# Spreading modulation rows with TensorE out of SBUF, and fewer VectorE steps in the choice of experts

## The chip, the cores and the metric

One core of one Trainium2 chip runs the whole program, both layers, in fp32. Time is device time of one launch, in microseconds; lower is better. Several runs are given by their median. One further execution was recorded by the hardware profiler, and all rows below are from it.

## The reference

Two post-norm layers over 384 tokens of 1024 columns: one tile of 128 context tokens and two tiles of 128 latent tokens (tiles 0, 1, 2). Cut to what matters here:

```python
shift1, scale1, gate1, shift2, scale2, gate2 = split(silu(cond) @ w_mod + b_mod, 6)   # one row for context, one for latents
h = x * (1 + scale1) + shift1
y = concat(attention(h), retention(h), diff_attention(h)) @ w_out
x = layer_norm(ALPHA * x + gate1 * y) * ln1_w + ln1_b
h = x * (1 + scale2) + shift2
g = argmax(h @ router_group)              # one of 4 groups
e = top_k((h @ router_expert)[g], 2)      # two of its 8 experts
x = layer_norm(ALPHA * x + gate2 * moe(h, g, e)) * ln2_w + ln2_b
```

The rows gate1, scale2, shift2 and gate2 multiply or add along the columns, the same for every token of a tile. An elementwise instruction needs them in all 128 partitions, so a row has to be spread over partitions first.

## The kernel before, in words

Each engine has its own instruction stream, written out by hand; semaphores tie them together. The streams of weights are units of 1 MB, loaded by the queue of SyncE (SP) in one fixed order (L910) into 21 places of SBUF, 13 of a ring and 8 of an arena. A load waits until its place has been released by the last instruction that used it, and all later loads stand behind it.

A layer goes through four stages.

- The front: input projection, attention, retention. Between the steps of the retention, TensorE computes the late blocks of the modulation (w_mod, L998), as fillers: block 1 holds gate1 and shift2, block 2 holds scale2 and gate2. A finished block stands in SBUF as `modrow_l`, with row k (context, latents) of column group g in partition 32g+k. `ret_out` (L1129) is the last step of the retention, and `add_up` on VectorE follows it.
- The output projection, with w_out in four units: `out_local` (L1234) takes the channels of the attention, `mix_T` (L1222) turns the other mixers, ScalarE copies them (L1829), and `out_rest` (L1242) adds their channels. The third tile goes last; after its part of a unit that unit's place is free. `wout_used` counts that, and `y_ready` says that a tile's rows are complete.
- The choice of experts, tile by tile: `mixed_rows` on VectorE forms ALPHA x + gate1 y, the moments and the modulated row h2 (L2116 to L2136); `rows_turn` (L1258) turns it, ScalarE copies it (L1840), `rows_logits` (L1267) gives 36 logits, `choose` (L2159 to L2182) picks a group and two experts in a chain of dependent VectorE steps, and the semaphore `chosen` releases rank products (L1277, L1280) and then `first_rows` (L1298), the gather of the first pair's tokens. Between them stand `fill` products (L1292), a fixed number of dummy products.
- The experts, in 16 pairs: `hidden` (L1365) twice a pair, `down` (L1389), with gather and scatter by indirect DMA on GpSimd (POOL). Then `final_sums` (L1436, L1440) and the second norm.

The modulation rows go through DRAM: SP stores block 1 and 2 (`store_rows`, L833), waits for the stores, and loads each row back as a tile of 128 partitions (`load_rows`, L822: gate1, ctx2, lat2, and ln1 from the weights). `load_late` does the same for gate2 (L845) and for ln2 from the weights (L842), near the end of the experts. On VectorE, L2449 to L2451 fold ln1 into the rows of ctx2 and lat2 before `mixed_rows`.

## Time and profile before

| | |
|---|---|
| median of 3 runs | 1126.06 us (1124.64 to 1127.91) |
| profiled execution, its own time | 1121.87 us |
| its span | 1120.0 us |
| mean granted clock of TensorE | 0.983 of full |
| TensorE busy | 1049.8 us, 94% |
| VectorE, ScalarE busy | 430.1 us, 215.9 us |
| DMA moved | 342.79 MB |

The span is the time from the first to the last instruction; 1.87 us of the execution's time lie around it. A busy share is an average over stages with different limits; rows of single stretches say which engine limits each.

### The profile page before, as it was taken

Reading aid. Unit: us, or ns where it says so; the run is one execution under the profiler, and the core shown is the slowest. Engines: PE = TensorE matmul, PEld = TensorE weight load, DVE = VectorE, ACT = ScalarE, POOL = GpSimd, SP = SyncE. Lnnn points to the kernel's source line nnn. Section 1 sums busy time; section 2 is a strip of 40 time slices with the busy share of each in tenths; the row PEclk is TensorE's granted clock in tenths of the full one; section 3 lists DMA queues with packets and bytes.
Section 4 is the critical chain, followed back from the end, with each engine's and each line's share of the span. In section 5 each row is a group of like instructions: output and inputs, shape, how many; then the busy total and the mean of one; then the engine's idle time right before and its main releaser. Section 6 shows DMA issues by size and latency. Waiting matters only on the chain.

```text
span 1120.0 us, 16760 instructions
## 1 busy us (share of the span) xinstructions
PE 1049.8 (94%) x6678; PEld 697.5 (62%) x6679; DVE 430.1 (38%) x1075; ACT 215.9 (19%) x536; POOL 178.2 (16%) x183
## 2 busy tenths in 40 slices
PE   5999999999999999979999999999999999999875
PEld 0865877658856565545548567785687656555532
DVE  0034645346764221121154445452668522212115
ACT  0322324301011111101112323341001111111111
POOL 0133302023101111111111200200511111111101
PEclk8999999999999999999999999999999999999998
DMA  8966942489799999999989922225897999999993
GB/s 354 271 147 129 382 173 90 144 284 349 300 420 419 418 418 419 419 417 419 419 310 264 310 75 76 90 76 195 297 413 300 377 419 419 418 419 418 418 398 159
DMA packets 102626, 342.79 MB, mean 306 GB/s; under 512 B 20300, under 2 KB 61308, under 8 KB 70420
## 3 DMA queue, kind: packets, MB, share of 16 engines
q1 hardware_dynamic: 88400, 313.47, 72.6%
q0 software_dynamic: 12416, 18.79, 5.6%
q10 hardware_dynamic: 1732, 9.45, 2.1%
q8 instruction: 54, 0.88, 0.3%
q14 instruction: 24, 0.20, 0.1%
HBM read 337.76 MB, written 28.25 MB: 327 GB/s over the span
## 4 chain that ended last, share of the span: by engine, by line
PE 70%; DMA 14%; SPq 6%; DVE 5%; ACT 2%; issue 2%; POOL 1%; ACTq 0%; POOLq 0%; DVEq 0%
PE ps L1058 17%; PE ps L1365 11%; PE ps L1051 9%; SPq L910 6%; PE ps L1389 5%; DMA expert_rows<-arena 4%; PE ps L998 3%; PE ps L1242 3%; DMA ring<-in_exp_w_down 3%; DMA arena<-in_exp_w_down 3%; DMA arena<-in_exp_w_up 3%; PE ps L1234 2%; DMA ring<-in_w_mod 2%; PE ps L1332 2%; PE ps L1440 2%
## 5 line engine op out<-in xcount | busy, mean ns | idle before, releaser
L1058 PE MATMUL ps<-ring,arena 128*128 128x256 f32 (+1 forms) x960 | 197.2, 363 | 2.1 <-ACT arena L1689 2.1
L1365 PE MATMUL ps<-ring,arena 128*64 128x256 f32 x1264 | 183.6, 381 | 11.7 <-ACT arena L1751 7.0
L1058 PEld LDWEIGHTS ps<-ring,arena 128*128 128x128 f32 x960 | 168.4, 192 | 24.4 <-issue 5.1
L1365 PEld LDWEIGHTS ps<-ring,arena 128*64 128x64 f32 x1264 | 113.6, 137 | 59.7 <-ACT arena L1751 9.2
L1051 PE MATMUL ps<-arena,ring 128*128 128x384 f32 x288 | 96.9, 490 | 0.5 <-ACT arena L1694 0.5
L1365 PE MATMUL ps<-arena 128*64 128x256 f32 x512 | 93.7, 381 | 1.2 <-ACT arena L1751 0.9
L1389 PE MATMUL ps<-ring,arena 128*64 128x512 f32 x296 | 89.6, 614 | 5.1 <-DMA ring<-in_exp_w_down 4.2
L2278 DVE TENSOR_TENSOR arena<-arena,ps 128x256 f32<-128x256 f32 x32 | 13.5, 421 | 190.8 <-ACT arena L1756 190.8
L2563 POOL DMA_INDIRECT arena<-token_rows,arena x30 | 30.7, 1022 | 310.8 <-PE ps L1332 140.9
L1051 PEld LDWEIGHTS ps<-arena,ring 128*128 128x128 f32 x288 | 53.3, 190 | 36.6 <-issue 1.8
L2285 DVE COPY arena<-ps 128x512 f32<-128x512 f32 x32 | 22.1, 691 | 124.7 <-PE ps L1389 73.5
L1365 PEld LDWEIGHTS ps<-arena 128*64 128x64 f32 x512 | 57.1, 137 | 15.9 <-ACT arena L1751 1.3
L998 PE MATMUL ps<-ring,cond 128*32 128x512 f32 x344 | 47.6, 665 | 12.4 <-DMA ring<-in_w_mod 12.3
L1756 ACT ACTIVATE arena<-ps 128x256 f32<-128x256 f32 x32 | 12.3, 384 | 219.7 <-PE ps L1365 219.7
L1242 PE MATMUL ps<-ring,arena 128*128 128x256 f32 x240 | 53.9, 380 | 0.0
L1389 PEld LDWEIGHTS ps<-ring,arena 128*64 128x64 f32 x296 | 26.7, 141 | 43.5 <-issue 40.7
L1694 ACT ACTIVATE arena<-ps 128x256 f32<-128x256 f32 (+2 forms) x62 | 25.4, 415 | 143.9 <-PE ps L1058 98.0
L1242 PEld LDWEIGHTS ps<-ring,arena 128*128 128x128 f32 x240 | 45.1, 190 | 5.9
L1389 PE MATMUL ps<-arena 128*64 128x512 f32 x120 | 43.6, 596 | 5.0 <-DMA arena<-in_exp_w_down 2.8
L1332 PEld LDWEIGHTS ps<-kc,arena 128*128 128x128 f32 x256 | 31.1, 194 | 24.4 <-issue 24.3
L1774 ACT ACTIVATE arena<-ps 128x512 f32<-128x512 f32 x32 | 19.1, 598 | 137.8 <-PE ps L1389 80.8
L2569 POOL DMA_INDIRECT expert_rows<-arena x30 | 30.9, 1030 | 63.2 <-DVE arena L2285 43.4
(311 smaller groups left out, 1462.8 us busy)
## 6 DMA issues: line engine op xcount, KB each, us to landing
ring<-in_exp_w_gate SPq DMA_DIRECT2D x45, 1024.0 KB, 23.8
ring<-in_w_mod SPq DMA_DIRECT2D x43, 1024.0 KB, 6.9
ring<-in_exp_w_down SPq DMA_DIRECT2D x38, 1024.0 KB, 25.9
ring<-in_exp_w_up SPq DMA_DIRECT2D x36, 1024.0 KB, 25.8
ring<-in_w_in SPq DMA_DIRECT2D x24, 1024.0 KB, 12.9
arena<-in_exp_w_up SPq DMA_DIRECT2D x17, 1024.0 KB, 23.9
arena<-in_exp_w_gate SPq DMA_DIRECT2D x15, 1024.0 KB, 28.0
arena<-in_exp_w_down SPq DMA_DIRECT2D x15, 1024.0 KB, 28.2
```

Source lines behind the costliest of these rows:

```text
L910: sp.dma_start(dst, src).then_inc(ring_full[place].sem, 16)
L998: mm = pe.matmul(ps[32 * g:32 * g + 32, bank, 0:512], cond[:, ch, :], weights[:, 512 * g:512 * g + 512], start=(ch == 0), stop=(ch == CH - 1))
L1051: mm = pe.matmul(out[:, 0:TOKENS], w[:, ch, :], hT[:, ch, :], start=(ch == 0), stop=(ch == CH - 1))
L1058: mm = pe.matmul(out[:, 0:w], hT[:, ch, where * P:(where + 1) * P], unit(l, name)[:, ch, 0:w], start=(ch == 0), stop=(ch == CH - 1))
L1234: pe.matmul(ps[:, 2 * t + u // 2, (u % 2) * UCOL:(u % 2 + 1) * UCOL], mixed(ch, t), unit(l, name)[:, ch, :], start=(ch == 0 and u % 2 == 0 ...
L1242: mm = pe.matmul(ps[:, 2 * t + u // 2, (u % 2) * UCOL:(u % 2 + 1) * UCOL], mixed(ch, t), unit(l, ("wout", u))[:, ch, :], start=False, stop ...
L1332: mm = pe.transpose(ps[:, bank, k * P:(k + 1) * P], src[:, 4 * b + k::CH], ident)
L1365: mm = pe.matmul(ps[64 * w:64 * w + 64, i % 2, kind * FF:(kind + 1) * FF], xgT[:, ch, w * SLOTS:(w + 1) * SLOTS], weights[:, ch * FF:(ch + ...
L1389: mm = pe.matmul(ps[64 * w:64 * w + 64, 5 + n, :], hidT[i % 2][:, j, 64 * w:64 * w + 64], weights[:, j * D + n * 512:j * D + (n + 1) * 512 ...
L1694: act.activation(dst, job_view(j, n, dst), ACT.Copy, scale=RET_SCALE if kind == "rkT" else 1.0)\
L2563: pool.indirect_dma_start(xr[i % 2], None, h2d, bass.IndirectOffsetOnAxis(ap=idxu[:, 2 * i + 1:2 * i + 2], axis=0), bounds_check=TOKENS, o ...
L2569: pool.indirect_dma_start(rows, bass.IndirectOffsetOnAxis(ap=idxu[:, 2 * i:2 * i + 1], axis=0), result_rows(i), None, bounds_check=ROWS - ...
```

## The change: what it does

Modulation rows no longer pass through DRAM. `spread_rows` makes the tiles on TensorE: a product of a selecting column of the identity, broadcast over 128 columns of weights, with two partitions of `modrow_l` (rows 32g and 32g+1) gives row k in all 128 partitions of a PSUM bank. Four such products of 512 columns make a step, and there are three steps a layer: steps 0 and 1 between the retention's steps (gate1 and shift2 of the context, then of the latents), step 2 inside the output projection (both scale2). `copy_spread` on ScalarE copies the four banks of a step into the places that the loads filled before. `ret_scores` of the third tile waits for the first copies, `out_local` of tile 0 for the second, `mix_T` of tile 1 and VectorE's row steps for the third.

gate2 and ln2 are prepared in rows: four small DMAs of ScalarE's queue bring gate2's rows, and two of SP's bring ln2's, into spare columns of the bias tile (`late_source`). `late_rows`, eight products of 256 columns, spreads half of their columns before each half of the last pair's `hidden`; `copy_late_rows` copies them; `final_sums` waits for both.

On VectorE, `choose` uses the engine's max instruction (eight largest of a row) and comparisons against its first two results, and forms the two one-hot tables only after `chosen`. Tile 1's first half of the gated rows is formed ahead of the first choice, as tile 2's was already. Two semaphores for the copies of an expert's rows (`row_act`, `row_dve`) become one, `row_copied`.

The places of all units and the fills stay as they are.

```diff
-    for n, step in ((4, ("states", 0)), (2, ("scores", 0)), (2, ("scores", 1)), (0, ("out", 0)), (3, ("scores", 2)),
-                    (0, ("out", 1)), (3, ("out", 2)), (len(late), None)):
+    for n, step in ((4, ("states", 0)), (2, ("scores", 0)), (2, ("scores", 1)), (0, ("out", 0)), (0, ("spread", 0)), (3, ("scores", 2)),
+                    (0, ("out", 1)), (3, ("out", 2)), (0, ("spread", 1)), (len(late), None)):
...
+SPREAD_BANKS = ((2, 3, 7, 5), (0, 2, 3, 7), (2, 3, 4, 5))
 FINAL_BANKS = ((4, 7), (0, 1), (2, 3))
+LATE_BANKS = ((PAIRS - 2) % 2, 2, 3, MARKS_BANK)
...
-            def load_rows(l, name):
-
-                before = SPOT[l, ("rows", name)][2]
-                wait_released(sp, *before)
-                for k in range(2):
-                    if name == "ln1":
-                        src = (ln1_w, ln1_b)[k][l:l + 1]
-                    elif name == "gate1":
-                        src = mod_row(l, "gate1", k)
-                    else:
-                        src = mod_row(l, ("scale2", "shift2")[k], ("ctx2", "lat2").index(name))
-                    sp.dma_start(row_tile(l, name, k), src.to_broadcast([P, D])).then_inc(rows_in.sem, 16)
-
-            def mod_row(l, name, k):
-                b = 1 if name in ROWS_LATE[1] else 2
-                c0 = D * ROWS_LATE[b].index(name)
-                return modd[l, b - 1, k:k + 1, c0:c0 + D]
-
-            def store_rows(l, b):
-
-                wait_drained(sp, l, JOB_NO["mod", b, CH - 1])
-                for k in range(2):
-                    sp.dma_start(modd[l, b - 1, k, :].rearrange("(g n) -> g n", g=4), modrow_l[b - 1][k::32, :])\
-                        .then_inc(rows_stored.sem, 16)
-                sp.wait_ge(rows_stored.sem, rows_stored.at(l, 32 * b))
-
-            def load_late(l, name):
-
-                wait_released(sp, *SPOT[l, ("late", name)][2])
-                for k in range(2):
-                    if name == "ln2":
-                        sp.dma_start(late_tile(l, "ln2", k), (ln2_w, ln2_b)[k][l:l + 1].to_broadcast([P, D]))\
-                            .then_inc(ln2_in.sem, 16)
-                    else:
-                        sp.dma_start(late_tile(l, "gate2", k), modd[l, 1, k:k + 1, D:2 * D].to_broadcast([P, D]))\
-                            .then_inc(gate2_in.sem, 16)
+            def load_rows(l):
+
+                wait_released(sp, *SPOT[l, ("rows", "ln1")][2])
+                for k, row in enumerate((ln1_w, ln1_b)):
+                    sp.dma_start(row_tile(l, "ln1", k), row[l:l + 1].to_broadcast([P, D])).then_inc(rows_in.sem, 16)
+
+            def load_late(l):
+
+                wait_released(sp, l, ("arena", BIAS_PLACE))
+                for k, row in enumerate((ln2_w, ln2_b)):
+                    sp.dma_start(late_source()[32 * (2 + k):32 * (2 + k) + 4, :],
+                                 row[l, :].rearrange("(q n) -> q n", q=4)).then_inc(bias_in.sem, 16)
...
-                store_rows(l, 1)
-                load_rows(l, "gate1")
-                load_rows(l, "ln1")
-                store_rows(l, 2)
-                load_rows(l, "ctx2")
-                load_rows(l, "lat2")
+                load_rows(l)
+                load_late(l)
...
+            def spread_rows(l, r):
+
+                b = 1 if r < 2 else 2
+                wait_drained(pe, l, JOB_NO["mod", b, CH - 1])
+                if r:
+                    pe.wait_ge(spread_copied.sem, spread_copied.at(l, r))
+                for n, bank in enumerate(SPREAD_BANKS[r]):
+                    g, k = (n, r) if r < 2 else (n % 2, n // 2)
+                    col = K_ID + 32 * g + k
+                    mm = pe.matmul(ps[:, bank, :], kc[32 * g:32 * g + 2, col:col + 1].to_broadcast([2, P]),
+                                   modrow_l[b - 1][32 * g:32 * g + 2, :], start=True, stop=True)
+                mm.then_inc(spread_ready.sem, 1)
...
+                if t == 1:
+                    pe.wait_ge(spread_copied.sem, spread_copied.at(l, 3))
...
                     pe.wait_ge(ret_done.sem, ret_done.at(l, TILES))
+                    pe.wait_ge(spread_copied.sem, spread_copied.at(l, 2))
...
-                pe.wait_ge(row_act.sem, row_act.at(l, i))
-                pe.wait_ge(row_dve.sem, row_dve.at(l, i))
+                pe.wait_ge(row_copied.sem, row_copied.at(l, 2 * (i)))
...
+            def late_rows(l, n):
+
+                if n == 0:
+                    pe.wait_ge(bias_in.sem, bias_in.at(l, bias_in.step))
+                    pe.wait_ge(pt_copied.sem, pt_copied.at(l, 1))
+                    pe.wait_ge(hid_ready.sem, hid_ready.at(l, PAIRS - 1))
+                    pe.wait_ge(xt_act.sem, xt_act.at(l, PAIRS))
+                    pe.wait_ge(xt_dve.sem, xt_dve.at(l, PAIRS))
+                else:
+                    pe.wait_ge(late_copied.sem, late_copied.at(l, 1))
+                for q in range(2):
+                    for g in range(4):
+                        rows4 = slice(32 * g, 32 * g + 4)
+                        col = K_ID + 32 * g + 2 * n + q
+                        mm = pe.matmul(ps[:, LATE_BANKS[g], 256 * q:256 * q + 256], kc[rows4, col:col + 1].to_broadcast([4, P]),
+                                       late_source()[rows4, :], start=True, stop=True)
+                mm.then_inc(late_ready.sem, 1)
...
+                    if i == PAIRS - 1:
+                        late_rows(l, 0)
                     hidden(l, i, 0)
+                    if i == PAIRS - 1:
+                        late_rows(l, 1)
...
+                spread_rows(l, 2)
                 mix_T(l, 0)
...
+            def copy_spread(l, r):
+
+                act.wait_ge(spread_ready.sem, spread_ready.at(l, r + 1))
+                for n, bank in enumerate(SPREAD_BANKS[r]):
+                    k = r if r < 2 else n // 2
+                    if r < 2:
+                        name, row = (("gate1", k), (("ctx2", "lat2")[k], 1))[n // 2]
+                    else:
+                        name, row = ("ctx2", "lat2")[k], 0
+                    if n % 2 == 0:
+                        wait_released(act, *SPOT[l, ("rows", name)][2])
+                    ins = act.activation(row_tile(l, name, row)[:, 512 * (n % 2):512 * (n % 2) + 512], ps[:, bank, :], ACT.Copy)
+                ins.then_inc(spread_copied.sem, 1)
...
+            def copy_late_rows(l, n):
+                act.wait_ge(late_ready.sem, late_ready.at(l, n + 1))
+                if n == 0:
+                    for name in ("gate2", "ln2"):
+                        wait_released(act, *SPOT[l, ("late", name)][2])
+                for g in range(4):
+                    ins = act.activation(late_tile(l, ("gate2", "ln2")[g // 2], g % 2)[:, 512 * n:512 * n + 512],
+                                         ps[:, LATE_BANKS[g], :], ACT.Copy)
+                ins.then_inc(late_copied.sem, 1)
...
+                act.wait_ge(job_act.sem, job_act.at(l, job_act.step))
+                for k in range(2):
+                    for h in range(2):
+                        part = 64 + 32 * h + k
+                        act.dma_start(late_source()[32 * k + 2 * h:32 * k + 2 * h + 2, :],
+                                      modrow_l[1][part:part + 1, :].rearrange("p (q n) -> p q n", q=2)).then_inc(bias_in.sem, 16)
+                copy_spread(l, 2)
...
-                if t < TILES - 1:
+                if t == 0:
                     dve.wait_ge(y_ready.sem, y_ready.at(l, t + 1))
                     dve.tensor_tensor(z.rearrange("p (a b) -> p a b", a=2), ps[:, 2 * t:2 * t + 2, :],
                                       gate1.rearrange("p (a b) -> p a b", a=2), ALU.mult).then_inc(gated.sem, 1)
@@ -2119,16 +2165,17 @@
                     chain.link(dve.scalar_tensor_tensor(xt, xt, ALPHA, z, ALU.mult, ALU.add))
                     moments(t, chain, var1)
                 else:
-                    spread(t, chain, var1, half_rows(l, 1, y_ready, TILES, gated, TILES, chain))
+                    spread(t, chain, var1, half_rows(l, t, 1, y_ready, t + 1, gated, t + 1, chain))
...
-            def pick(src, weights, best, t, out, tmp, chain, n):
-
-                top, mark = gst[:, best, t:t + 1], gst[:, 7, t:t + 1]
-                chain.link(dve.tensor_reduce(top, src, AX.X, ALU.max))
-                chain.link(dve.scalar_tensor_tensor(tmp, src, top, kc[:, weights:weights + n], ALU.is_equal, ALU.mult))
-                chain.link(dve.tensor_reduce(mark, tmp, AX.X, ALU.max))
-                chain.link(dve.tensor_scalar(out, tmp, mark, None, ALU.is_equal))
-
             def choose(l, t, chain):
 
 
@@ -2158,24 +2197,34 @@
                 dve.wait_ge(logits_ready.sem, logits_ready.at(l, t + 1))
                 dve.tensor_copy(logit[:, t, :], ps[:, 0, t * 64:t * 64 + GROUPS + EXPERTS]).then_inc(logits_copied.sem, 1)
                 dve.wait_ge(logits_copied.sem, logits_copied.at(l, t + 1))
-                pick(groups, K_TB4, 0, t, goh[:, t, :], gtmp[:, t, :], chain, GROUPS)
-                chain.link(dve.tensor_scalar(goh[:, t, :], goh[:, t, :], -1.0, -NEG_INF, ALU.add, ALU.mult))
+                best, mark = gst[:, 0, t:t + 1], gst[:, 7, t:t + 1]
+                marked, mask = gtmp[:, t, :], goh[:, t, :]
+                chain.link(dve.tensor_reduce(best, groups, AX.X, ALU.max))
+                chain.link(dve.scalar_tensor_tensor(marked, groups, best, kc[:, K_TB4:K_TB4 + GROUPS], ALU.is_equal, ALU.mult))
+                chain.link(dve.tensor_reduce(mark, marked, AX.X, ALU.max))
+                chain.link(dve.tensor_scalar(mask, marked, mark, NEG_INF, ALU.is_lt, ALU.mult))
                 chain.link(dve.tensor_tensor(em[:, t, :].rearrange("p (g e) -> p g e", g=GROUPS),
                                              experts.rearrange("p (g e) -> p g e", g=GROUPS),
-                                             over(goh[:, t, :], PER_GROUP), ALU.add))
-                pick(em[:, t, :], K_TB32, 1, t, oh[:, 0, t, :], et[:, t, :], chain, EXPERTS)
-                chain.link(dve.scalar_tensor_tensor(em[:, t, :], oh[:, 0, t, :], 2 * NEG_INF, em[:, t, :], ALU.mult, ALU.add))
-                pick(em[:, t, :], K_TB32, 2, t, oh[:, 1, t, :], et[:, t, :], chain, EXPERTS)
-                ins = dve.tensor_tensor(mcount[:, t, :], oh[:, 0, t, :], oh[:, 1, t, :], ALU.add)
+                                             over(mask, PER_GROUP), ALU.add))
+
+                keys = et[:, t, :]
+                chain.link(dve.max(top[:, t, :], em[:, t, :]))
+                chain.link(dve.scalar_tensor_tensor(keys, em[:, t, :], top[:, t, 0:1], kc[:, K_TB32:K_TB32 + EXPERTS],
+                                                    ALU.is_equal, ALU.add))
+                chain.link(dve.scalar_tensor_tensor(keys, em[:, t, :], top[:, t, 1:2], keys, ALU.is_ge, ALU.mult))
+                chain.link(dve.max(kept[:, t, :], keys))
+                ins = dve.tensor_scalar(mcount[:, t, :], keys, kept[:, t, 1:2], None, ALU.is_ge)
...
+                dve.tensor_scalar(oh[:, 0, t, :], keys, kept[:, t, 0:1], None, ALU.is_equal)
+                chain.link(dve.tensor_scalar(oh[:, 1, t, :], keys, kept[:, t, 1:2], None, ALU.is_equal))
...
-                half_rows(l, 0, wout_used, 2, half_gated, 1, chain)
+                half_rows(l, 2, 0, wout_used, 2, half_gated, 1, chain)
+                half_rows(l, 1, 0, wout_used, 2, half_gated, 2, chain)
```

## Rows read from the trace of the kernel before

**Rows 1.** The page: busy time, share, instructions; the chain that ended last.

```profile
PE 1049.8 (94%) x6678; PEld 697.5 (62%) x6679; DVE 430.1 (38%) x1075; ACT 215.9 (19%) x536; POOL 178.2 (16%) x183
...
PE 70%; DMA 14%; SPq 6%; DVE 5%; ACT 2%; issue 2%; POOL 1%; ACTq 0%; POOLq 0%; DVEq 0%
```

**Rows 2.** Stretches: busy us (instructions) of each engine, clock, DMA share, GB/s.

```profile
229.00:257.00 28.00, 27.04 (x316) 14.58 (x308) 15.27 (x34) 1.20 (x2) 9.66 (x10) 1.00 0.95 325
257.00:303.00 46.00, 45.97 (x232) 40.87 (x233) 31.94 (x54) 3.38 (x8) 10.86 (x10) 1.00 0.83 324
297.40:303.00 5.60, 5.60 (x28) 4.93 (x27) 4.83 (x8) 0.00 (x0) 1.53 (x1) 1.00 0.19 37
303.00:565.00 262.00, 245.74 (x1788) 148.03 (x1788) 75.13 (x214) 38.83 (x80) 36.32 (x35) 0.98 1.01 417
806.00:852.00 46.00, 46.00 (x233) 40.87 (x233) 31.93 (x54) 3.38 (x8) 10.61 (x9) 1.00 0.83 325
863.60:866.90 3.30, 3.22 (x6) 1.53 (x6) 2.91 (x14) 0.00 (x0) 0.62 (x1) 0.50 1.03 432
873.00:1083.00 210.00, 196.60 (x1493) 119.37 (x1494) 54.11 (x141) 30.31 (x63) 31.77 (x31) 1.00 1.01 415
```

**Rows 3.** Timeline of TensorE, layer 0, output projection: start, duration, instruction, idle before.

```profile
253.35 0.84 PE L1129 MATMUL ps<-small,arena 64*128 64x64 f32 x12
254.11 1.92 PE L998 MATMUL ps<-ring,cond 128*32 128x512 f32 x16
257.03 2.86 PE L1234 MATMUL ps<-ring,arena 128*128 128x256 f32 x12 [0.99 <-DVE arena L2006]
259.72 0.71 PE L1222 MATMUL ps<-kc,arena 128*128 128x128 f32 x5
...
298.57 4.48 PE L1242 MATMUL ps<-ring,arena 128*128 128x256 f32 x20
```

**Rows 4.** Timeline of the SP queue, layer 0: start, time until the last issue, count.

```profile
241.59 3.11 SPq L833 DMA_DIRECT2D mod_rows<-arena  x2
250.48 0.83 SPq L822 DMA_DIRECT2D ring<-mod_rows  x2
...
259.06 1.75 SPq L822 DMA_DIRECT2D ring<-mod_rows  x4
...
286.97 14.29 SPq L910 DMA_DIRECT2D ring<-in_exp_w_up  x2
303.09 0.33 SPq L910 DMA_DIRECT2D ring<-in_exp_w_gate  x1
```

**Rows 5.** DMA in 40 slices of 0.4 us, from 292 to 308.

```profile
DMA  9999997421000000000000009776999999999898
```

**Rows 6.** Waits of VectorE, 257 to 303: total us, times, longest.

```profile
DVE arena L2449 <- DMA ring<-mod_rows: 7.2, 1, 7.2
```

**Rows 7.** Timeline of TensorE, a product of two row groups (fp32: two passes each).

```profile
627.36 0.91 PE L1151 MATMUL ps<-arena 32*128 32x384 f32 x4 [0.58 <-ACT arena L1694]
628.20 5.43 PE L1051 MATMUL ps<-arena,ring 128*128 128x384 f32 x16
```

**Rows 8.** One line of ScalarE: duration ns, min, median, max.

```profile
L1840 ACT ACTIVATE arena<-ps x12: 591/596/598, 287.0 to 860.5; 128x512 f32<-128x512 f32 x12
```

**Rows 9.** Timeline of TensorE, layer 1, choice of experts.

```profile
851.63 1.03 PE L1292 MATMUL ps<-kc 128*128 128x256 f32 x4
852.79 1.16 PE L1258 MATMUL ps<-kc,arena 128*128 128x128 f32 x8
...
856.70 2.82 PE L1292 MATMUL ps<-kc 128*128 128x512 f32 x6
859.36 1.05 PE L1258 MATMUL ps<-kc,arena 128*128 128x128 f32 x8
...
863.93 3.49 PE L1298 MATMUL ps<-arena 128*128 128x512 f32 x4
...
868.70 1.96 PE L1298 MATMUL ps<-arena 128*128 128x512 f32 x4
```

**Rows 10.** Timeline of VectorE, layer 1, choice for tile 0 and rows of tile 1.

```profile
840.60 0.20 DVE L2159 COPY arena<-ps 128x36 f32<-128x36 f32 x1 [3.11 <-PE ps L1267]
...
844.65 0.18 DVE L2172 COPY arena<-arena 128x32 f32<-128x32 f32 x1
844.87 0.25 DVE L2179 SCALAR_TENSOR_TENSOR arena<-arena,kc 128x32 f32<-128x32 f32 x1
...
852.84 0.69 DVE L2132 TENSOR_TENSOR arena<-ps,ring 128x512 f32<-128x512 f32 x1
```

**Rows 11.** Timeline of TensorE, end of the experts of layer 0.

```profile
554.54 3.62 PE L1365 MATMUL ps<-ring,arena 128*64 128x256 f32 x32
558.41 0.40 PE L1365 MATMUL ps<-ring,arena 128*64 128x256 f32 x1 [0.24 <-DMA tables<-in_exp_w_up]
...
564.23 3.65 PE L1389 MATMUL ps<-arena 128*64 128x512 f32 x16 [0.71 <-DMA arena<-in_exp_w_down]
```

**Rows 12.** The same of layer 1.

```profile
1076.85 3.67 PE L1365 MATMUL ps<-ring,arena 128*64 128x256 f32 x32 [0.81 <-DMA ring<-in_exp_w_gate]
1082.72 0.40 PE L1365 MATMUL ps<-ring,arena 128*64 128x256 f32 x1 [2.20 <-DMA arena<-in_exp_w_up]
```

**Rows 13.** DMA issues of the whole run: count, KB each, us to landing.

```profile
ring<-mod_rows SPq DMA_DIRECT2D x16, 512.0 KB, 6.3
```

More of the change, by code:

```diff
@@ L967, in _ @@
                                 load_item(l, o0, i)
[L968 to L970 removed]
+                    elif unit[0] not in ("item", "gath", "late"):
                         load(l, unit)
```

69 lines of the change are left out of this document (34 added, 35 removed).

## Prediction, before the changed kernel ran

> **What bounds the kernel now.** I read the page first, for who is busy: TensorE is at work in 94% of the span, and 70% of the chain that ended last is TensorE's [rows 1]. An average over stages says little, so next I cut the span into stretches [rows 2]. The reader is to see two regimes. In the output projection (257 to 303 in layer 0, 806 to 852 in layer 1) TensorE works 45.97 and 46.00 of 46 us: it has no room at all, while DMA is at 0.83. In the expert stages (303 to 565, 873 to 1083) DMA is at 1.01, with 415 to 417 GB/s, and TensorE has 16.3 and 13.4 us idle: there the stream of weights is the bound. Third, the junction between the two: what starts the stream? In the SP queue a load is issued at 286.97, and the next one stands until about 301, 286.97 plus 14.29 [rows 4]; from 297.4 to 303 DMA moves 37 GB/s [rows 2], and in the slices of that stretch it stands still for 11 slices of 0.4 us [rows 5]. It stands because places in SBUF come free only when the output projection has used w_out's third unit, in the first half of the products that start at 298.57 [rows 3]. So the stream starts when TensorE gets there, and then it is full until the end of the stage. The consequence carries this prediction: a microsecond put on TensorE before 303 moves the whole stream by a microsecond, and time saved on the SP queue, on DMA or on VectorE ahead of it only makes the hole wider. The last two views are of the ends of the expert stages, where TensorE waits for the last weights [rows 11, 12].
>
> **The change part by part.** *Removed from SP's queue:* the stores of the modulation rows, their waits and 16 broadcast loads of 512 KB [rows 13], with four of ln2 beside them. The queue stood about 9 us between the first store and the first broadcast, and was past its last one at 260.8 [rows 4]. SP then issues the next layer's loads some 10 us earlier, but the expert loads still wait for w_out's places. VectorE's 7.2 us wait for these rows [rows 6] shrinks, too; behind it VectorE has 14 us idle in that stretch [rows 2], and TensorE waits for it nowhere there. Both gains are costed at 0, covered by TensorE's full 46 us; without that cover they would be worth the hole of 5.6 us a layer.
>
> *Added on TensorE before the projection: three spreads.* Each is four fp32 products of 2 rows by 512 columns in row groups of the array; on four groups for the first two spreads, on two for the third. The nearest row is a product of two row groups: its four passes of 384 columns took 0.84 us to the next start, while the sixteen passes of full height after it took 5.43, or 0.34 each, so two groups ran nearly side by side [rows 7]. Scaled to 512 columns, 0.84 x 512/384 = 1.12 us for a spread on four groups if all four run side by side, and 2 x 1.12 = 2.2 for the third. Bounds: two passes alone, 2 x 0.34 x 512/384 = 0.9 us, and all eight one after another at 1.96/4 = 0.49 [rows 9], 3.9 us. I take 1.1, 1.1 and 2.15, near the row with the same form.
>
> *Where they fall.* The first two stand between fillers, and the only idle time there is 0.99 us before the projection [rows 3]. The first moves the retention's last product, which ends at 254.2, 253.35 plus 0.84 [rows 3], to 255.3. The second ends at 256.4; ScalarE then makes four copies of 0.60 [rows 8], 2.1 us with their overlap, and the projection now waits for them: 256.4 + 2.1 + 0.1 = 258.6 in place of 257.03, **+1.6**. Queued behind that wait is everything on TensorE. (The last fillers, 1.92 us, end at 258.3, inside it.) The third spread stands in the projection, where nothing hides it: **+2.15**. Its copies (2.1 us) lie before the copies of the transposed mixers on ScalarE; the next local product, 257.03 to 259.72 or 2.7 us [rows 3], covers all but 0.1. Together **+3.75 in layer 0 and +3.75 in layer 1**. The stream's start, at about 303, moves with it.
>
> The Trainium skill has a rule that speaks against this part: TensorEngine Tiling (Array Packing), section Performance Considerations, PSUM Bottleneck, says that after a tiling speed-up the copy out of PSUM may become the bottleneck, and to use both ScalarE and VectorE for it; here all copies are ScalarE's. The rows agree that a copy (2.1 us) is longer than its spread (1.1). By the rule the sum would be that of the third rival below, 1144 in place of 1135.5.
>
> *Merged semaphores* (one for both engines' copies of an expert's rows) take a wait away and add none: 0, hidden behind the stream. *ScalarE's four small DMAs* (gate2's rows into the bias place) cost about 2 us of its queue, by 0.33 to 0.5 us an issue as on SP, where the one at 303.09 took 0.33 [rows 4]; they stand at 259 to 261, where ScalarE has 3.4 us of work in 46 [rows 2]; behind them wait the third spread's copies, due only from 263.4: 0. ScalarE's new wait for them ahead of the tokens' turning comes 20 us later: 0.
>
> *The choice of experts.* The path from copy to `chosen` for tile 0 has 18 instructions from 840.60 to 844.83 [rows 10], 0.235 us each; the new one has 12, so about 2.85 us, 1.4 less, of which 0.4 comes back later for the one-hots. Of tile 1's rows a first half of two steps, 0.69 us each by the form of tile 2 [rows 10], goes ahead of the choice: with it VectorE is some 2.4 us ahead. But the engine behind is TensorE: the rows of tile 1 are turned at 852.79, right behind a fill that starts at 851.63 and takes 1.03 [rows 9], and the rows of tile 2 at 859.36, right behind fills of 2.82. The fills are dummy products of fixed number, and they stay. So VectorE's 2.4 us become **-0.15** in layer 1 (851.63 plus 1.03 is 852.66, and the turn can start there). In layer 0 the stream is already full then: 0. One more point: the first gather product took 3.49 us where its twin took 1.96 [rows 9], at a granted clock of 0.50, the lower level [rows 2]. If TensorE's earlier work shifts that stretch onto fills, up to 1.5 us are gained; I take 0.
>
> *Spreading gate2 and ln2 at the layer's end* (late_rows, before each half of the last pair's hidden products; final_sums waits for its copies, four of 0.60 that lie beside 3.6 us of hidden products [rows 11]): twice eight products of 256 columns on four groups, so two rounds: per round 2 passes, 0.84 x 256/384 = 0.56, 1.12 a time by columns; with fixed parts perhaps 1.3. I take 1.2, two of them 2.4. In layer 0 hidden(15,0) stands at 554.54 with no idle time before it, the second half waits 0.24 and the last down product 0.71 [rows 11]; 2.4 less 0.24 is **+2.1**. In layer 1 the same places have 0.81 and 2.20 us idle [rows 12]: **0**.
>
> *Sum*: 3.75 + 2.1 + 3.75 - 0.15 = +9.45 on the profiled execution's 1121.87: about 1131.3. That execution lies 0.37% below the median of the runs, 1126.06; on the median the sum gives 1135.5.
>
> **Rivals.** *Not slower: the stream starts by what SP does.* If the load that stands until 301 was held by SP's own lateness and not by TensorE, the hole of 5.6 us [rows 2] would close in each layer: 1126 - 11 = 1115. It decides if the first load after the hole is issued before 301. Against it: SP sits at that load for 14 us [rows 4] while TensorE has no idle time. Also for it: the 2.1 MB of gate2 and ln2 rows leave the end of each stream, at 417 GB/s [rows 2] 5 us; but they are issued behind the last weights.
>
> *No change: the saving on VectorE comes through.* If the choice is held by VectorE rather than by the fills, 2.4 us a layer, and if the stretch at the lower clock goes as well, 1.5 a layer, +9.45 - 7.8 = +1.65: 1127.7. It decides from 6 us on. For it: VectorE's chain alternates with TensorE's products there; against: the turns start right behind fills, with no idle time before them [rows 9].
>
> *Slower still: the copies bound.* If ScalarE's copies come late, behind its other work, the second and the third spread each cost another 2.1: 4 x 2.1 = 8.4, and 1144. For it: no copy runs beside its product; against: ScalarE's idle time there.
>
> *One after another.* If narrow products don't share the array, the spreads cost 3.9 each: 11.7 less 0.99 is 10.7 a layer, the ends 2 x 3.9 = 7.8 less 0.24 and 3.0: +33.8, 1160. Against: the row of two groups [rows 7].
>
> **How the numbers follow.** Forecast 0.65, its own range 1130 to 1140 (spreads between 0.9 and 1.5 us, the end of layer 0 between 1.3 and 2.8, the clock's 1.5). Stream freed by SP 0.12; VectorE's saving 0.13; copies 0.07; one after another 0.03. The predicted time is 1135. The range, 1124 to 1145, takes in the forecast, VectorE's saving (with its own 3.4 us below) and the copies, 0.85 together, and leaves out 0.15. About 0.3%, 3.4 us, is what a measurement of this kernel can tell. Faster 0.13, within it 0.15, slower 0.72.
>
> **What would show it.** New products of 2 rows of about 1.1, 1.1 and 2.15 us; the projection's first product 1.6 later, at 258.6; the first load after the hole 3.75 later, at 304.7 in place of about 301, and the hole longer than 5.6; VectorE's 7.2 us wait gone and TensorE no earlier for it; `chosen` after 2.9 us; in layer 0 hidden(15,1) 2.1 later than the stream, in layer 1 not. Wrong it would be if TensorE had idle time in the projection that these views hide, if the first load after the hole were issued earlier than before, or if the fills and the choice came out shorter together.

## The result, and the profile after

The changed kernel is slower: 1130.97 us (median of 9 runs, 1127.7 to 1134.02) against 1124.64 us (9 runs, 1122.5 to 1127.91); ratio 1.0063, 95% interval 1.005 to 1.0076, so some 7.1 us. The forecast was +9.45 on 1126.06, so 1135, range 1124 to 1145. The profiled execution took 1129.74 us (before 1121.87) with a span of 1127.6 (before 1120.0).

The page after, the same two rows as in [rows 1]:

```profile
PE 1061.1 (94%) x6790; PEld 701.2 (62%) x6791; DVE 432.3 (38%) x1055; ACT 236.1 (21%) x576; POOL 180.2 (16%) x183
...
PE 75%; DMA 13%; SPq 5%; DVE 3%; ACT 2%; issue 2%; POOL 0%; ACTq 0%; POOLq 0%; DVEq 0%
```

TensorE has 11.3 us more work in a span 7.6 us longer, and its part of the chain that ended last has grown from 70 to 75%. The stretches after, with the same columns as [rows 2]:

```profile
257.30:305.30 48.00, 48.00 (x240) 41.44 (x241) 33.36 (x52) 5.74 (x13) 12.37 (x9) 1.00 0.51 196
297.20:305.30 8.10, 8.10 (x39) 7.12 (x38) 5.67 (x12) 0.00 (x0) 1.53 (x1) 1.00 0.14 26
808.70:812.10 3.40, 3.40 (x20) 0.60 (x16) 3.23 (x7) 2.06 (x4) 3.09 (x4) 0.51 1.01 422
871.60:874.00 2.40, 2.40 (x13) 1.44 (x12) 1.92 (x10) 0.00 (x0) 0.83 (x1) 1.00 1.05 434
```

The projection of layer 0, 257.3 to 305.3, is again without a gap: 48.00 of 48.00 us. The hole in the DMA stream is wider, as forecast: 8.1 us at 26 GB/s in place of 5.6 us at 37 [rows 2]. The rows 808.7 and 871.6 are about the clock, to which I come back.

TensorE, ScalarE and the SP queue around the start of layer 0's projection. They answer to [rows 3, 4]; L1186 is `spread_rows`, L973 the last fillers, L1226 `out_local`, L1213 `mix_T`, L1766 `copy_spread`:

```profile
253.16 0.84 PE L1105 MATMUL ps<-small,arena 64*128 64x64 f32 x12
253.93 1.14 PE L1186 MATMUL ps<-arena,kc 2*128 2x512 f32 x8
255.00 1.92 PE L973 MATMUL ps<-ring,cond 128*32 128x512 f32 x16
257.30 2.83 PE L1226 MATMUL ps<-ring,arena 128*128 128x256 f32 x12 [0.38 <-issue]
260.06 1.98 PE L1186 MATMUL ps<-arena,kc 2*128 2x512 f32 x8
261.98 0.76 PE L1213 MATMUL ps<-kc,arena 128*128 128x128 f32 x5
```

```profile
255.14 2.06 ACT L1766 ACTIVATE ring<-ps 128x512 f32<-128x512 f32 x4 [11.32 <-PE ps L1186]
...
257.72 3.00 ACTq L1867 DMA_DIRECT2D bias<-arena  x4
262.09 2.06 ACT L1766 ACTIVATE ring<-ps 128x512 f32<-128x512 f32 x4 [4.40 <-PE ps L1186]
```

```profile
230.28 10.40 SPq L891 DMA_DIRECT2D ring<-in_w_out  x4
...
289.28 14.29 SPq L891 DMA_DIRECT2D ring<-in_exp_w_up  x2
```

The products of a spread take 1.14 and 1.98 us (forecast 1.1 and 2.15). The second spread's copies end at 255.14 + 2.06 = 257.20, and `out_local` starts at 257.30: it waits for them, with the fillers hiding all but 0.4 us, as worked out. ScalarE's four DMA issues take 3.0 us (about 2 forecast), in its idle time ahead of the third spread's copies. To remove what lies ahead of the stage, I measure from the issue of w_out's first load to the end of SP's long stand (the second row of SP's fence): before, where w_out's first load was issued at 231.53, 286.97 + 14.29 - 231.53 = 69.73, after 289.28 + 14.29 - 230.28 = 73.29. So the stage is **3.56 us longer in layer 0; forecast 3.75**. In layer 1 the same two points give 69.72 and 74.51: **4.79 longer**, 1.2 more than in layer 0. Here is why, TensorE in layer 1:

```profile
807.75 1.29 PE L1186 MATMUL ps<-arena,kc 2*128 2x512 f32 x8
808.97 3.42 PE L973 MATMUL ps<-ring,cond 128*32 128x512 f32 x16
...
871.83 1.96 PE L1290 MATMUL ps<-arena 128*128 128x512 f32 x4
```

Behind the second spread (807.75) the same sixteen entries of fillers take 3.42 us in place of 1.92. The row of stretches from 808.70 shows what that is: granted clock 0.51, the lower level (1.2 GHz), with TensorE busy 3.40 of 3.40 us. The first gather product, which had met the lower level before (3.49 us in [rows 9]), takes 1.96 at 871.83 now, at clock 1.00.

VectorE: what is left of its 7.2 us wait [rows 6], and the choice for tile 0 in layer 1, which answers to [rows 10] (first instruction, the one that releases `chosen`, first one-hot):

```profile
DVE arena L2497 <- ACT ring L1766: 3.4, 1, 3.4
```

```profile
849.21 0.20 DVE L2198 COPY arena<-ps 128x36 f32<-128x36 f32 x1 [1.06 <-PE ps L1259]
...
851.89 0.18 DVE L2219 COPY arena<-arena 128x32 f32<-128x32 f32 x1
852.11 0.24 DVE L2226 TENSOR_SCALAR arena<-arena 128x32 f32<-128x32 f32 x1
```

The wait is 3.4 us, now for ScalarE; the forecast had it gone. The choice takes 849.21 to 852.07, 2.86 us (forecast 2.85, before 4.23).

Where the span's 7.6 us come from, by the issue times of SP's loads in both traces: -1.25 us before w_out (before any part of the change has run), +3.56 in the projection of layer 0, -0.06 from there to the front of layer 1, +1.57 inside that front (where nothing is changed, and a stretch at the lower clock lies at 702.5 to 706.5 in the trace after alone), +4.79 in the projection of layer 1, -1.99 from there to the first gather, +0.5 in the rest of layer 1 and its end, +0.45 in the end's TensorE and VectorE work. The two projections, 8.35 us, are what was forecast at 7.5; of the rest, +1.57 and most of -1.99 are where stretches at the lower clock happened to lie in one execution. So the parts had to be measured alone.

### The profile page after: what moved, and what is told of

It is laid out like the page before. It is cut to its first block, busy times and chain, and to the rows that moved or that the text cites. A ratio compares the mean times of both kernels' runs of the same rounds, so it can differ in the third digit from the quotient of the medians.

```text
span 1127.6 us, 16976 instructions
## 1 busy us (share of the span) xinstructions
PE 1061.1 (94%) x6790; PEld 701.2 (62%) x6791; DVE 432.3 (38%) x1055; ACT 236.1 (21%) x576; POOL 180.2 (16%) x183
## 4 chain that ended last, share of the span: by engine, by line
PE 75%; DMA 13%; SPq 5%; DVE 3%; ACT 2%; issue 2%; POOL 0%; ACTq 0%; POOLq 0%; DVEq 0%
PE ps L1033 16%; PE ps L1357 11%; PE ps L1026 8%; PE ps L1380 6%; DMA expert_rows<-arena 5%; PE ps L1234 5%; SPq L891 5%; PE ps L973 4%; DMA arena<-in_exp_w_down 3%; PE ps L1226 3%; DMA ring<-in_exp_w_down 3%; PE ps L1324 2%; DMA ring<-in_w_mod 2%; PE ps L1448 2%; PE ps L1127 1%
## 5 line engine op out<-in xcount | busy, mean ns | idle before, releaser
L1357 PE MATMUL ps<-ring,arena 128*64 128x256 f32 x1264 | 183.7, 381 | 8.6 <-ACT arena L1778 5.0
L1357 PEld LDWEIGHTS ps<-ring,arena 128*64 128x64 f32 x1264 | 113.3, 137 | 56.7 <-ACT arena L1778 7.2
L1357 PE MATMUL ps<-arena 128*64 128x256 f32 x512 | 93.8, 381 | 2.1 <-ACT arena L1778 1.8
L1357 PEld LDWEIGHTS ps<-arena 128*64 128x64 f32 x512 | 57.0, 137 | 16.9 <-ACT arena L1778 2.6
L973 PE MATMUL ps<-ring,cond 128*32 128x512 f32 x344 | 48.9, 682 | 12.3 <-DMA ring<-in_w_mod 12.2
```

Source lines behind the costliest of these rows:

```text
L973: mm = pe.matmul(ps[32 * g:32 * g + 32, bank, 0:512], cond[:, ch, :], weights[:, 512 * g:512 * g + 512], start=(ch == 0), stop=(ch == CH - 1))
L1357: mm = pe.matmul(ps[64 * w:64 * w + 64, i % 2, kind * FF:(kind + 1) * FF], xgT[:, ch, w * SLOTS:(w + 1) * SLOTS], weights[:, ch * FF:(ch + ...
```

## The experiments

Twelve kernels, each run 4 to 12 times and compared with the kernel before on the same chip (its median there 1123.2 to 1124.0). "Projection" is the stage's growth in layers 0 and 1, measured in the kernel's own profile between the two points used above.

| kernel | median us | ratio (95%) | projection us |
|---|---|---|---|
| spreads_only | 1134.75 | 1.0094 (1.0076 to 1.0111) | +4.78, +4.79 |
| choice_only | 1123.0 | 0.9998 (0.9987 to 1.0008) | 0, 0 |
| late_only | 1123.3 | 0.9995 (0.9984 to 1.0006) | 0, 0 |
| third_twice | 1137.99 | 1.0122 (1.0101 to 1.0142) | +8.60, +8.20 |
| wide_dummies | 1129.58 | 1.0059 (1.0044 to 1.0073) | +3.24, +3.25 |
| narrow_dummies | 1133.7 | 1.009 (1.0076 to 1.0105) | +3.15, +3.15 |
| spreads_and_choice | 1132.28 | 1.0081 (1.0062 to 1.01) | +3.56, +4.84 |
| unit_order | 1123.13 | 1.0 (0.9984 to 1.0016) | -3.45, -3.45 |
| wide_double | 1138.48 | 1.0143 (1.0126 to 1.0161) | +7.35, +7.36 |
| narrow_double | 1149.16 | 1.023 (1.0215 to 1.0246) | +11.47, +11.46 |
| choice_and_late | 1122.18 | 0.9992 (0.998 to 1.0005) | 0, 0 |
| tall_double | 1137.13 | 1.0115 (1.0099 to 1.0132) | +6.57, +6.57 |

### The parts alone

**spreads_only**: the kernel before, with the first three functions of the change.

```diff
+                    elif kind == "spread":
+                        spread_rows(l, i)
...
                 out_local(l, 0, (0, 1))
+                spread_rows(l, 2)
                 mix_T(l, 0)
...
-                store_rows(l, 1)
-                load_rows(l, "gate1")
                 load_rows(l, "ln1")
                 store_rows(l, 2)
-                load_rows(l, "ctx2")
-                load_rows(l, "lat2")
```

> The kernel before with the three spreads ahead of and inside the output projection alone; gate2 and ln2 come from DRAM as before, and choose is the old one (the merged semaphore row_copied is in it). Theory (TensorE's added work ahead of w_out's release moves the weight stream): about 3.6 us a layer, 7.1 us in all, ratio 1.006; the first expert load after the hole 3.5 us later than the stage's start moves it. Rival A (the stream is set by SP and DMA, so removing the row loads must show a gain): ratio 0.997 or less. Rival B (the copies bound): about 15 us, ratio 1.013. The place of the three or four stretches at the lower granted clock can move the single profile by 1.5 us each.

Measured 1.0094 (1.0076 to 1.0111): more than the whole change, though the two intervals touch. TensorE behind the second spread in layer 0, and the granted clock of that stretch:

```profile
256.40 1.17 PE L1208 MATMUL ps<-arena,kc 2*128 2x512 f32 x8
257.50 3.54 PE L995 MATMUL ps<-ring,cond 128*32 128x512 f32 x16
260.97 2.86 PE L1248 MATMUL ps<-ring,arena 128*128 128x256 f32 x12
```

```profile
257.10:260.90 3.80, 3.80 (x22) 0.60 (x16) 3.63 (x8) 2.06 (x4) 3.49 (x5) 0.55 0.00 0
```

It is the picture of the changed kernel's layer 1, here in layer 0 (and in layer 1 as well): the fillers behind the spread take 3.54 us at clock 0.55, though TensorE is busy 3.80 of 3.80 us. Rival A has fallen; the direction of the theory holds; the size does not, and is taken up below.

**choice_only**: the VectorE part alone.

```diff
-                pick(groups, K_TB4, 0, t, goh[:, t, :], gtmp[:, t, :], chain, GROUPS)
...
+                chain.link(dve.max(top[:, t, :], em[:, t, :]))
...
-                half_rows(l, 0, wout_used, 2, half_gated, 1, chain)
+                half_rows(l, 2, 0, wout_used, 2, half_gated, 1, chain)
+                half_rows(l, 1, 0, wout_used, 2, half_gated, 2, chain)
```

> The kernel before with the VectorE part alone: the shorter choose, and tile 1's rows in halves. Theory (the fills and TensorE's order hold the choice): 0 to -0.4 us, ratio 1.000. Rival (the saving on VectorE comes through, 1 to 2.4 us a layer): -2 to -4.8 us, ratio 0.996 to 0.998.

Measured 0.9998 (0.9987 to 1.0008): VectorE's shorter chain doesn't come through, at most 1.5 us of it.

**late_only**: gate2 and ln2 spread by TensorE at the layer's end, nothing else.

```diff
+                    if i == PAIRS - 1:
+                        late_rows(l, 0)
                     hidden(l, i, 0)
+                    if i == PAIRS - 1:
+                        late_rows(l, 1)
...
-                    elif unit[0] == "late":
-                        load_late(l, unit[1])
```

> The kernel before with the spreading of gate2 and ln2 at the layer's end alone (late_rows; ScalarE's four small DMAs from the rows of block 2); gate1, scale2 and shift2 come through DRAM as before. Theory: +1.8 to +2.1 us in layer 0, where hidden(15,0) has no idle time before it, about 0.5 in layer 1: ratio 1.002. Rival (2.1 MB less in each stream lets the last weights land earlier): -1 to -3 us, ratio 0.998.

Measured 0.9995 (0.9984 to 1.0006): at most 0.7 us lost, so my +2.1 us is not there. The end of layer 0 in the changed kernel, then in late_only (L1418 and L1428 are `late_rows`, L1357 and L1366 `hidden`):

```profile
555.14 1.15 PE L1418 MATMUL ps<-bias,kc 4*128 4x256 f32 x16
556.22 3.67 PE L1357 MATMUL ps<-ring,arena 128*64 128x256 f32 x32
559.82 1.14 PE L1418 MATMUL ps<-bias,kc 4*128 4x256 f32 x16
```

```profile
557.01 1.14 PE L1428 MATMUL ps<-bias,kc 4*128 4x256 f32 x16
559.08 0.40 PE L1366 MATMUL ps<-ring,arena 128*64 128x256 f32 x1 [0.92 <-DMA tables<-in_exp_w_up]
```

The products of late_rows are as long as I thought (1.14 us each), but in late_only TensorE is early enough that after both of them it still waits 0.92 us for the last weights. The kernel before was late there because of this stretch in its trace:

```profile
500.00:510.00 10.00, 6.63 (x20) 2.32 (x21) 0.42 (x2) 0.37 (x1) 0.00 (x0) 0.66 1.02 418
```

In the execution that I predicted from, one down product from 503.37 to 509.60 took 6.2 us where choice_only's took 3.65, at a granted clock of 0.66 over those 10 us. From there to the layer's end TensorE ran without waiting for a weight, 2.5 to 2.8 us behind its place in choice_only and late_only, measured against the landing of the last pair's gate weights. The same two places in choice_only, which has no late_rows:

```profile
551.79 3.67 PE L1366 MATMUL ps<-ring,arena 128*64 128x256 f32 x32 [0.64 <-DMA ring<-in_exp_w_gate]
557.36 0.40 PE L1366 MATMUL ps<-ring,arena 128*64 128x256 f32 x1 [1.90 <-DMA tables<-in_exp_w_up]
```

"No idle time before hidden(15,0)" [rows 11] was a property of that execution, not of the kernel: the two waits add to 0.24 us there, and to between 1.1 and 3.1 us in the nine other traces without late_rows. In the changed kernel's own trace, where the granted clock from 500 to 510 is 0.83, no wait is left behind late_rows, so that execution may have paid part of their 2.3 us.

**choice_and_late**: both parts that put nothing on TensorE ahead of the projection, shown as lines added to the kernel before.

```diff
+                        late_rows(l, 0)
...
+                half_rows(l, 1, 0, wout_used, 2, half_gated, 2, chain)
```

> The two parts of the change that put nothing on TensorE ahead of w_out's release: the VectorE part and the spreading of gate2 and ln2 at the layer's end; the other rows through DRAM as before. Theory: 0 to -1.5 us, ratio 0.999 to 1.000; if the change's difference to the spreads alone (about 3 us) belongs to these two parts, -3 us, 0.997.

Measured 0.9992 (0.998 to 1.0005), 0.9 us less at the middle: the lowest median of all, but not told apart from the kernel before. **spreads_and_choice**, shown in the same way:

```diff
+                spread_rows(l, 2)
...
+                half_rows(l, 1, 0, wout_used, 2, half_gated, 2, chain)
```

> The three spreads and the VectorE part together, gate2 and ln2 from DRAM. If the parts simply add, the ratio is that of the spreads alone (1.009) less 0.0002. If the VectorE part pays only where the spreads are in (it shortens the stretch between the later release of w_out and the first gather), about 1.006, as the whole change.

Measured 1.0081, between the two answers; its interval holds both the sum of the two parts (1.0092) and, just, the whole change (1.0063). The whole change's distance to the spreads alone is not settled by it.

### Time on TensorE, or something about the spreads?

**third_twice**: the changed kernel, the third spread's products done twice.

```diff
+                for again in range(2 if r == 2 else 1):
                     for n, bank in enumerate(SPREAD_BANKS[r]):
```

> The changed kernel with the four products of the third spread done twice (the second time over the first's result). Theory: each microsecond on TensorE in the projection moves the stream: 2.0 us a layer more, +4.0 over the changed kernel, ratio to the kernel before about 1.010. Rival (there is slack behind the projection, so that only the waits for the copies cost): as the changed kernel, 1.006.

Measured 1.0122, 0.0059 or 6.6 us over the changed kernel for 4.0 us of products: no slack, and more than the time itself. The stretches among and behind the products:

```profile
263.20:269.80 6.60, 6.60 (x20) 4.38 (x17) 2.45 (x2) 2.73 (x6) 3.35 (x4) 0.50 0.71 270
812.70:815.90 3.20, 3.20 (x17) 0.83 (x10) 3.06 (x5) 2.14 (x5) 2.96 (x4) 0.50 1.04 433
822.50:826.00 3.50, 3.50 (x13) 2.85 (x12) 1.56 (x2) 2.46 (x6) 1.00 (x1) 0.56 0.39 110
```

In layer 0 the doubled third spread stands at 260.49, and TensorE runs at the lower clock from inside it for 6.6 us, all busy. In layer 1 the stretch at 812.7 lies behind the second spread, as in the changed kernel, and the one at 822.5 behind the doubled third.

**wide_dummies** and **narrow_dummies** take the spreads apart: the same places in the kernel before, no copies, no waits for copies, all rows through DRAM; in the one products of 128 rows, in the other the spreads' own shape.

```diff
+            def dummies(r):                       # wide
+                fill(2, 1 if r < 2 else 2, 512)
+                fill(3, 1, 128 if r < 2 else 64)
...
+                for n, bank in enumerate(((2, 3, 7, 5), (0, 2, 3, 7), (2, 3, 4, 5))[r]):      # narrow
+                    pe.matmul(ps[:, bank, :], kc[32 * g:32 * g + 2, col:col + 1].to_broadcast([2, P]),
+                              kc[32 * g:32 * g + 2, 0:512], start=True, stop=True)
```

> The kernel before with dummy products of full height (128 rows, their results written over) at the three places of the spreads: 512 and 128 columns at the first two, twice 512 and once 64 at the third, about 1.2, 1.2 and 2.0 us of TensorE; no copies, no waits, row loads through DRAM as before. Theory (time on TensorE ahead of w_out's release is all that counts): 3.4 us a layer (4.4 less the idle 0.99), 6.8 in all, ratio 1.006. If narrow products or the waits lower the clock on top of it, this stays at 1.006 while the two below and the spreads alone go to 1.009, and no stretch at the lower clock lies behind the dummies. Rival (SP's queue and DMA set the start): 1.000.

> The kernel before with the spreads' own products (2 rows, row groups, 4 x 512 columns) as dummies on constants at the same three places; no copies, no waits for copies, row loads as before. Theory of time alone: 4.26 less 0.99 is 3.3 us a layer, ratio 1.006, as the wide ones. Theory of the clock (products that use 2 of 128 rows bring the lower clock into the projection): 5 us a layer, 1.009, with a stretch at clock 0.5 behind the second or third place in the profile.

Measured 1.0059 and 1.009. TensorE and the clock around the wide ones:

```profile
243.39 1.30 PE L1297 MATMUL ps<-kc 128*128 128x512 f32 x4
...
258.00 1.35 PE L1297 MATMUL ps<-kc 128*128 128x512 f32 x4
...
263.83 2.05 PE L1297 MATMUL ps<-kc 128*128 128x512 f32 x6
```

```profile
243.00:268.00 25.00, 25.00 (x209) 15.64 (x209) 15.61 (x34) 1.36 (x3) 13.78 (x13) 1.00 0.75 242
```

Time alone gives what I had worked out for it, 3.24 us a layer and 1.0059. Narrow products of nearly the same time (1.14, 1.14 and 1.98 us) cost 1.009, as much as spreads_only's 1.0094: so copies, waits and the freed SP queue add up to about nothing; by the two intervals, to less than some 3 us either way. But narrow_dummies' one profile shows no stretch at the lower clock in the projections, where it grew no more than wide_dummies (3.15 against 3.24 us); it was the fastest of its five runs (1131.31). Nor does the mean granted clock tell the two kernels' runs apart: 0.982 in both. So at this dose it is not shown that the clock makes the difference between 1.009 and 1.0059, and the dose was doubled.

**wide_double** and **narrow_double**: each place's products twice.

```diff
+                for again in range(2):                                                        # wide
...
+                for n, bank in enumerate(2 * ((2, 3, 7, 5), (0, 2, 3, 7), (2, 3, 4, 5))[r]):  # narrow
```

> The wide dummies done twice at each place (about 8.8 us of TensorE a layer, less 0.99 idle). Theory of time: 7.6 us a layer more than before, +15.2, ratio 1.0135. It is the measure for the next one, which has nearly the same time on TensorE.

> The narrow dummies done twice at each place (about 8.5 us of TensorE a layer, less 0.99 idle). If narrow products bring the lower clock into the projection, more of them bring it surely: the profile shows a stretch at clock 0.5 among or behind them in each layer, and the ratio is 0.003 to 0.006 above the wide ones' (1.017 to 1.020). If only time counts, 1.013, and the difference between the single dummies was chance.

Measured 1.0143 and 1.023: for less time in products, 9.8 us more; the mean granted clock of the runs is 0.984 and 0.977. TensorE in narrow_double (L1207 the dummies, L998 fillers, L1243 `out_local`) and its stretches:

```profile
242.05 2.18 PE L1207 MATMUL ps<-kc 2*128 2x512 f32 x16
...
247.91 3.22 PE L998 MATMUL ps<-ring,cond 128*32 128x512 f32 x16
...
267.14 3.70 PE L1207 MATMUL ps<-kc 2*128 2x512 f32 x16
...
271.68 4.13 PE L1243 MATMUL ps<-ring,arena 128*128 128x256 f32 x12
```

```profile
242.00:262.00 20.00, 20.00 (x182) 9.97 (x180) 10.25 (x26) 0.00 (x0) 6.89 (x7) 0.83 0.78 257
262.00:283.00 21.00, 21.00 (x106) 14.74 (x99) 12.49 (x14) 2.17 (x5) 9.18 (x9) 0.92 0.71 273
243.60:250.40 6.80, 6.80 (x44) 1.45 (x40) 1.79 (x4) 0.00 (x0) 4.51 (x5) 0.51 1.08 346
271.20:274.40 3.20, 3.20 (x11) 2.66 (x10) 0.00 (x0) 0.81 (x2) 1.74 (x2) 0.50 1.06 394
```

The fillers behind the first dummies take 3.22 us in place of 1.9, `out_local` behind the third 4.13 in place of 2.75; TensorE is busy 20.00 of 20 and 21.00 of 21 us, and the mean clock is 0.83 and 0.92, with two stretches at the lower level in it. Layer 1 shows the same: +11.46 us against layer 0's 11.47.

**tall_double** changes one thing in narrow_double: 32 rows of each row group in place of 2.

```diff
-                    pe.matmul(ps[:, bank, :], kc[32 * g:32 * g + 2, col:col + 1].to_broadcast([2, P]),
-                              kc[32 * g:32 * g + 2, 0:512], start=True, stop=True)
+                    pe.matmul(ps[:, bank, :], kc[32 * g:32 * g + 32, col:col + 1].to_broadcast([32, P]),
+                              kc[32 * g:32 * g + 32, 0:512], start=True, stop=True)
```

> The narrow dummies done twice, with one thing changed: each product takes all 32 rows of its row group (32 constants of the identity's column by 32 rows) in place of 2, so that four groups fill 128 rows (two of them 64 rows, at the third place). Instructions, columns, banks and time on TensorE are the same, about 8 us a layer. If the few rows in use bring the lower clock, the stretches at clock 0.5 behind the first places vanish and the ratio falls to 1.013 to 1.016. If it is the splitting into row groups itself, nothing changes: 1.023, with 7 us at clock 0.5 in each layer's retention and 3.5 us more in the projection.

Measured 1.0115 (1.0099 to 1.0132), by its middle a little under what was expected without the lower clock. The same lines:

```profile
242.45 2.00 PE L1207 MATMUL ps<-kc 32*128 32x512 f32 x16
...
246.39 1.92 PE L998 MATMUL ps<-ring,cond 128*32 128x512 f32 x16
...
264.33 3.70 PE L1207 MATMUL ps<-kc 32*128 32x512 f32 x16
...
268.56 2.75 PE L1243 MATMUL ps<-ring,arena 128*128 128x256 f32 x12
```

```profile
242.00:262.00 20.00, 20.00 (x203) 10.81 (x203) 13.07 (x30) 0.32 (x1) 9.53 (x9) 1.00 0.81 266
262.00:283.00 21.00, 21.00 (x103) 16.50 (x102) 12.14 (x12) 1.80 (x5) 6.54 (x6) 1.00 0.82 326
```

The same number of products with the same columns (2.00 and 3.70 us) leaves the clock at 1.00, fillers and `out_local` at 1.92 and 2.75 us, and the projection grows by 6.57 us a layer, which is their time: 2.0 + 2.0 + 3.7 less 0.99 is 6.7. It is not the splitting into row groups; it is the products of 2 rows.

The other traces bear this out. Between w_out's first load and the end of SP's long stand, the six kernels with products of 2 rows show a stretch at the lower clock in 8 of 12 cases (two layers of one trace each; the changed kernel in one layer, narrow_dummies in none); the eight others, the kernel before among them, in 0 of 16.

### The converse

**unit_order**: the VectorE part, and w_out's third unit used up before its fourth.

```diff
                 out_local(l, 1, (2, 3))
                 rows_logits(l, 0)
-                out_rest(l, 1, (2, 3))
-                out_local(l, 2, (2, 3))
-                out_rest(l, 2, (2, 3))
+                out_rest(l, 1, (2,))
+                out_local(l, 2, (2,))
+                out_rest(l, 2, (2,))
+                out_rest(l, 1, (3,))
+                out_local(l, 2, (3,))
+                out_rest(l, 2, (3,))
```

> The kernel before with the VectorE part, and with w_out's third unit used up for tiles 1 and 2 before its fourth, so that its place comes free about 3.6 us earlier while TensorE has the same work. Theory (the stream starts when TensorE releases w_out's places): one unit of 1 MB, 2.5 us, moves into the hole; -2.5 us in layer 0 and 0 to -2.5 in layer 1, where tile 1's later rows can hold the first gather: ratio 0.996 to 0.998. Rival (the stretch up to the first gather sets the stream, not the release): 1.000 or slower by tile 1's delay, 1.003.

Measured 1.0. SP's queue in layer 0:

```profile
288.46 10.83 SPq L911 DMA_DIRECT2D ring<-in_exp_w_up  x2
304.57 0.33 SPq L911 DMA_DIRECT2D ring<-in_exp_w_gate  x1
```

The long stand is 3.46 us shorter (10.83 in place of 14.29), and one unit lands in the old hole; but the next load waits for the fourth unit as before (304.57 less the entry's 1.48 is 303.09), and in layer 1 the lead is gone by the first gather: with an entry 2.20 us later than before, the load behind the gather is issued 2.15 and lands 2.25 us later. So "the stream starts at the third unit's release" is too narrow. What moved the stream in the other runs fits TensorE's whole path up to the first gather, which any product put ahead of it lengthens; that path was not changed alone.

## Why the prediction was right, and where its steps failed

- **TensorE has no room, and its time passes on**: right. 3.4 us forecast for pure time in the dummies, 3.24 measured in the profile and 1.0059 in the runs; 6.57 a layer for 6.7 us in tall_double. The point where it passes on was drawn too narrowly: with the third unit's place free 3.46 us earlier, unit_order measured 1.0.
- **The spreads' price**: 3.75 us a layer, measured 3.56 (layer 0, at the full clock). The row of two row groups was the right one to scale from.
- **Freed SP queue, fewer bytes**: worth nothing that can be told, as said; SP stands in the wider hole (8.1 us).
- **Copies as the bound** (the rule of the Trainium skill, TensorEngine Tiling (Array Packing), section Performance Considerations, PSUM Bottleneck): copies are longer than their spread (2.06 against 1.14 us), the case that the page warns of, but the fillers hid them but for 0.4 us. Spreads with copies (1.0094) and bare narrow products (1.009) lie 0.0004 apart, uncertain by about 0.0023; the 8.4 us of the third rival would be 0.0075.
- **Choice of experts at -0.15**: 0.9998, in keeping with it; the 2 to 4.8 us of the rival are not there. In the changed kernel's layer 1 the first gather comes 2.0 us earlier relative to the projection, 1.5 of it because the lower clock lay elsewhere; the stream was then already behind (a load issued at 879.54 landed 7.0 us later; before, 4.9).
- **The step that failed: late_rows at +2.1 in layer 0.** Measured -0.6 us (0.9995, up to +0.7). I read a place without idle time off one execution in which a stretch at the lower clock had made TensorE late.
- **The step that is missing: the clock.** I let the lower clock only give something back (up to 1.5 us). Measured, narrow products bring it: 1.023 against 1.0143 for wide ones and 1.0115 for narrow ones of 32 rows; at the single dose (1.009 against 1.0059) only the ratios say so. In the changed kernel's trace the lower clock took 1.2 us in layer 1's projection, and 1.5 us that it had cost at the first gather before were not there.

The whole change's 7.1 us is thus about the two projections at the full clock, 2 x 3.56; that the rest comes to nothing was not foreseen in its parts, and is luck. Of the 4.5 us between the forecast of 1135.5 and the measured 1130.97, 1.4 come from the base: three runs of the kernel before gave 1126.06, nine gave 1124.64.

The parts make 1.0094, 0.9998 and 0.9995, together 1.0087; the whole is 1.0063 (1.005 to 1.0076). The 2.7 us between them are open, and by the four intervals together (about 0.0027, or 3 us) they may be chance. spreads_only keeps one store and gate2's loads that the whole doesn't have, and where the stretches at the lower clock fall differs from one execution to the next; none of the runs tells these apart. The merged semaphores were not measured alone either. It was not tried to give the changed kernel's own spreads 32 rows; an estimate from tall_double and wide_dummies is that this would take the clock's part off and still leave some 3.2 us a layer. No version beat the kernel before beyond what can be measured.

## What to carry to other kernels

Before moving work from a queue with slack onto an engine, look at the one stretch where it will stand: where that engine is busy 46.00 of 46 us and the next stage's stream waits for it, each microsecond is paid, and the freed queue only waits longer. A missing idle gap in one execution is weak evidence if a stretch at the lower clock lies ahead of it; look for the granted clock of the stage before. And a product that spreads a row needs few rows of the array, but a dummy that took a whole row group of 32 cost the same time (2.00 and 3.70 us) and kept the clock; with real rows that is still to be tried.

## What was unexpected of the hardware

The granted clock fell to the lower level with TensorE without any idle time, among and behind products of 2 rows: 0.51 for 6.8 us from 243.6 and 0.50 for 3.2 us from 271.2 in narrow_double, much the same in layer 1; with 32 rows a group, none. The Trainium skill, TensorE: Matmul & The Clock Gate, section Why this matters for your kernels, advises against idle gaps between matmuls to keep the throughput up; in these stretches there was no gap, so here the clock was lost in another way.
